# Slots, load order and late tables in layer 0 of an eight-core flow-matching step

## The chip, the cores and the metric

The kernel is one program for the 8 cores of one Trainium2 chip. Each core works alone on its own 1536 tokens, with its own copy of the weights in HBM; nothing is exchanged. The metric is device time in microseconds of the slowest core. The compute engines of a core are TensorE (PE), VectorE (DVE), ScalarE (ACT) and GpSimd (POOL). SyncE (SP) only issues transfers, and POOL issues others through a queue of its own.

## What is computed

A four-layer backbone on 1024 features. Layers 0 and 2 mix with attention, layers 1 and 3 with a convolution module, and each is followed by a squared-ReLU MLP. Every sub-layer is conditioned by shift, scale and gate vectors that come from a small product (adaLN).

```python
def adaln(cond, w, b):                     # six modulation vectors
    m = jax.nn.silu(cond) @ w + b
    return jnp.split(m, 6, axis=-1)

for l in range(DEPTH):                     # xp context tokens, xs latent tokens
    sh1, sc1, g1, sh2, sc2, g2 = adaln(c, w_ada[l], b_ada[l])
    hp = modulate(rms_norm(xp, norm_g[l, 0]), sh1c, sc1c)
    hs = modulate(rms_norm(xs, norm_g[l, 0]), sh1, sc1)
    if l % 2 == 0:
        yp, kp, vp = na_context(hp, w_qkv[i], w_o[i])
        ys = na_latent(hs, cache_k[:, i], cache_v[:, i], w_qkv[i], w_o[i], rpb[i])
    else:
        yp, ys = conv_module(hp, ...), conv_module(hs, ...)
    xp, xs = xp + g1c * yp, xs + g1 * ys
    hp = modulate(rms_norm(xp, norm_g[l, 1]), sh2c, sc2c)
    hs = modulate(rms_norm(xs, norm_g[l, 1]), sh2, sc2)
    xp = xp + g2c * sq_relu_mlp(hp, w_up[l], w_down[l])
    xs = xs + g2 * sq_relu_mlp(hs, w_up[l], w_down[l])
```

The keys and values of the attention layers are outputs too.

## The kernel before

**Layout.** x stands transposed in SBUF (xTs), features on the partitions in 8 chunks, tokens in three tiles t = 0, 1, 2 of 512. hTs is its normed and modulated form in bf16. One region, `big`, holds in attention the values (Vb, bytes 0 to 24576), the attention output oT (24576 to 49152, 3072 bytes for each of the 8 head pairs), q and k of two head pairs, four staging buffers stg of 2 KB, and the cached keys and values ckT and cvb. Another, `scr`, holds six buffers for squares, two bias tables tab and the exponentials.

**Weights.** All weights but the conditioning ones of layers 1 to 3 are cut to pieces of 128 x 4096 values (2 MB of f32 in HBM, 1 MB of bf16 in SBUF), numbered in the order of use. They go through a ring of three slots. POOL issues each load (L1559) when the slot's former piece has been used, in the order of its own instruction stream: a load that waits holds up all that is behind it on POOL. In layer 0 twelve pieces carry the conditioning weights ("ada", j = 0 to 11). The product of each is 32 matmuls of 128x2 (L1027), and DVE adds the bias to give four of 48 columns of mods. Piece 3 completes the shift and scale of the first norm (coef), so no chunk of hTs can be written before it. The order is ada 0 to 3, qk 0, v 0, v 1, qk 1, ada 4, ada 5, qk 2, ada 6, ada 7, qk 3, ada 8, ada 9, o 0, o 1.

**The plan.** `make_plan` writes out five lists, one for each engine, with every instruction in its order and with the count of the semaphore that it waits for. Nothing is decided at run time. `Plan.bank` picks the PSUM bank that has been free longest. Work that may come later is put into `late` (row sums of the squares, with a lag in ticks) and `later` (the multiplies that norm a chunk), and `tick` or `want_normed` put it into the lists.

**The start.** SP loads vecs and x tile 0. ACT squares it (L1225), PE sums the rows with a matrix of ones (nsum, L1038), ACT forms the reciprocal root (L1240, L1246), DVE multiplies (L1416) and ACT scales, shifts and writes hTs (L1261). Then, for each tile t, attention's first part runs q and k projections (L1064) and four v products of 128 tokens (L1064), in tile 0 also those of head pair 1. Between the v products of tile t the squares and sums of tile t + 1 stand. k and v leave PSUM by a DVE copy to one of the four stg buffers (staged, L1440). From there POOL casts them to bf16 (L1576, L1582) and SP stores them in f32 (kv_store, L1679, 256 KB). A buffer may be written again when both are done.

**Attention's steps.** For 8 head pairs hp there are 16 steps each: scores on PE (L1097), bias addition on DVE (L1455), exponential on ACT (L1280, L1286, L1289), values and row sums on PE (L1125, L1128), and the division (L1297, L1302, L1463). Between them stands a stream of the q, k and v products that later head pairs need, nine matmuls for each two steps in head pairs 0 to 3. The conditioning products 4 to 9 are put between the steps by `ada_now`. A head pair's bias table is loaded when the table two before it has been used up.

These lines set the loads at the start and the three conditioning products ahead of the first projection:

```python
    for n in range(3):
        p.load_piece(n)
...
    def drop_piece(self, n):
        self.load_piece(self.place[n], ("products", self.count["products"]))
```

## Time and profile before

| what | us |
|---|---|
| median of 3 runs (lowest, highest) | 2459.48 (2456.74, 2461.28) |
| the profiled execution: its own time | 2459.26 |
| its span, core 5, the slowest | 2457.7 |
| spans of the other cores | 2443.3 to 2455.0 |
| PE busy on core 5 | 2319.0 (94%) |
| DVE, ACT, POOL busy | 1469.0, 1323.7, 278.8 |
| first matmul of the first MLP | 384.46 |

All eight cores have a mean granted clock of 0.983 to 0.985 of full speed. A timeline row gives the start in us from the start of the span, the duration, the engine, the line, the operation and in brackets how long the engine was idle before it and what released it. A transfer has an issue (by POOL or SP) and a landing, and the profile gives the time between them. Matmul rows of one group overlap a little, so that of 128x512 columns one takes 0.216 us from start to start at 2.4 GHz and 0.43 at 1.2 GHz.

### The profile page before, as it was taken

Reading aid. Unit: us, or ns where it says so; the run is one execution under the profiler, and the core shown is the slowest. Engines: PE = TensorE matmul, PEld = TensorE weight load, DVE = VectorE, ACT = ScalarE, POOL = GpSimd, SP = SyncE. Lnnn points to the kernel's source line nnn. Section 1 sums busy time; section 2 is a strip of 40 time slices with the busy share of each in tenths; the row PEclk is TensorE's granted clock in tenths of the full one; section 3 lists DMA queues with packets and bytes.
Section 4 is the critical chain, followed back from the end, with each engine's and each line's share of the span. In section 5 each row is a group of like instructions: output and inputs, shape, how many; then the busy total and the mean of one; then the engine's idle time right before and its main releaser. Section 6 shows DMA issues by size and latency. Waiting matters only on the chain.

```text
span 2457.7 us, 41660 instructions; the slowest of 8 cores (2443.3 to 2457.7 us)
## 1 busy us (share of the span) xinstructions
PE 2319.0 (94%) x14828; PEld 1094.9 (45%) x14828; DVE 1469.0 (60%) x2008; ACT 1323.7 (54%) x2106; POOL 278.8 (11%) x411
## 2 busy tenths in 40 slices
PE   2799989999999989999999998999999998999998
PEld 1344544444444534444444544444444454444443
DVE  1466766778446587769345776687853667532324
ACT  2455777657353577648244677674744446620324
POOL 2111101000001141100002110000000114000000
PEclk9899999999999989999999999999999998999999
DMA  9745716756323306596233442366641530232222
GB/s 185 167 107 126 142 36 113 129 105 110 61 44 73 65 18 107 97 147 121 48 65 110 109 103 44 69 110 105 108 71 19 98 65 18 52 52 52 52 52 103
DMA packets 74210, 212.44 MB, mean 86 GB/s; under 512 B 7436, under 2 KB 13708, under 8 KB 73880
## 3 DMA queue, kind: packets, MB, share of 16 engines
q0 software_dynamic: 49168, 169.30, 39.8%
q1 hardware_dynamic: 24840, 40.46, 4.9%
q8 instruction: 124, 2.03, 0.3%
q14 instruction: 78, 0.64, 0.1%
HBM read 332.73 MB, written 31.48 MB: 148 GB/s over the span
## 4 chain that ended last, share of the span: by engine, by line
PE 84%; DMA 5%; DVE 4%; ACT 3%; issue 3%; SPq 0%; POOL 0%; DVEq 0%; ACTq 0%; POOLq 0%
PE ps L1015 60%; PE ps L1064 12%; DMA ring<-wall 3%; PE ps L1146 3%; PE ps L1097 2%; PE ps L1125 2%; PE ps L1038 2%; PE ps L1128 2%; DVE scr L1455 2%; DMA xTs<-xT 1%; ACT hTs L1261 1%; DVE xTs L1425 1%; DMA scr<-big 1%; DVE big L1535 1%; PE ps L1182 0%
## 5 line engine op out<-in xcount | busy, mean ns | idle before, releaser
L1015 PE MATMUL ps<-hTs,ring 128*128 128x512 bf16 x4160 | 910.3, 379 | 13.4 <-ACT hTs L1261 7.6
L1015 PE MATMUL ps<-big,ring 128*128 128x512 bf16 x3072 | 678.7, 379 | 0.0
L1015 PEld LDWEIGHTS ps<-hTs,ring 128*128 128x128 bf16 x4160 | 406.4, 98 | 506.4 <-issue 21.8
L1015 PEld LDWEIGHTS ps<-big,ring 128*128 128x128 bf16 x3072 | 300.4, 98 | 361.3 <-issue 0.2
L1425 DVE SCALAR_TENSOR_TENSOR xTs<-ps,mod,xTs 128x512 f32<-128x512 f32 x288 | 213.7, 749 | 374.7 <-PE ps L1015 348.4
L1431 DVE TENSOR_TENSOR big<-big 128x512 bf16<-128x512 f32 x384 | 261.8, 690 | 173.0 <-ACT big L1270 168.0
L1270 ACT ACTIVATE big<-ps 128x512 f32<-128x512 f32 x384 | 224.1, 590 | 251.1 <-PE ps L1015 213.2
L1225 ACT ACTIVATE scr<-xTs 128x512 bf16<-128x512 f32 x200 | 121.6, 623 | 287.6 <-DVE xTs L1425 247.7
L1455 DVE SCALAR_TENSOR_TENSOR scr<-ps,vecs_s,scr 128x512 f32<-128x512 f32 (+1 forms) x320 | 194.8, 664 | 36.3 <-PE ps L1097 35.4
L1064 PE MATMUL ps<-hTs,ring 128*128 128x512 bf16 x768 | 193.8, 393 | 15.6 <-ACT hTs L1261 8.4
L1280 ACT ACTIVATE scr<-scr 128x1024 bf16<-128x1024 f32 (+1 forms) x160 | 147.2, 920 | 105.9 <-DVE scr L1455 105.9
L1215 ACT ACTIVATE ada_first<-ada_first 128x1024 f32<-128x1024 f32 x144 | 152.2, 1057 | 94.6 <-DVE ada_first L1399 73.8
L1559 POOL DMA_DIRECT2D ring<-wall x104 | 74.5, 717 | 1086.0 <-PE ps L1015 518.7
L1215 ACT ACTIVATE big<-big 128x1024 f32<-128x1024 f32 x144 | 152.2, 1057 | 76.4 <-DVE big L1399 73.4
L1399 DVE TENSOR_TENSOR ada_first<-big,scond_r 128x1024 f32<-128x1024 bf16 x144 | 175.5, 1219 | 21.9 <-DMA big<-wada 21.3
L1399 DVE TENSOR_TENSOR big<-big,scond_r 128x1024 f32<-128x1024 bf16 x144 | 175.5, 1219 | 0.0
L1416 DVE TENSOR_TENSOR scr<-xTs,ps 128x512 f32<-128x512 f32 x216 | 138.3, 683 | 47.4 <-ACT ps L1246 43.1
L1261 ACT ACTIVATE hTs<-scr,mod,coef 128x512 bf16<-128x512 f32 x192 | 141.5, 803 | 32.6 <-DVE scr L1416 32.6
L1125 PE MATMUL ps<-scr,big 128*64 128x256 bf16 (+3 forms) x1024 | 118.4, 275 | 1.9 <-ACT scr L1280 1.4
L1064 PEld LDWEIGHTS ps<-hTs,ring 128*128 128x128 bf16 x768 | 69.8, 100 | 110.4 <-issue 45.4
L1128 PE MATMUL ps<-scr,onesb 128*64 128x256 bf16 (+3 forms) x1024 | 113.8, 269 | 0.0
L1440 DVE COPY big<-ps 128x512 f32<-128x512 f32 x96 | 66.0, 687 | 74.7 <-PE ps L1064 65.0
(94 smaller groups left out, 1898.5 us busy)
## 6 DMA issues: line engine op xcount, KB each, us to landing
ring<-wall POOLq DMA_DIRECT2D x104, 1024.0 KB, 10.4
big<-wada POOLq DMA_DIRECT2D x72, 512.0 KB, 6.8
kTo<-big SPq DMA_DIRECT2D x48, 256.0 KB, 2.6
vo<-big SPq DMA_DIRECT2D x48, 256.0 KB, 2.1
scr<-tabs POOLq DMA_DIRECT2D x16, 736.0 KB, 8.6
yT<-scr SPq DMA_DIRECT2D x24, 256.0 KB, 2.1
xTs<-xT POOLq DMA_DIRECT2D x2, 2048.0 KB, 30.5
scr<-big SPq DMA_DIRECT2D x64, 54.0 KB, 7.3
```

The costliest lines, as they stand in the source:

```text
L1015: ins = e.matmul(ps[b], lhsT=wv[:, kc, fc * fw:(fc + 1) * fw], rhs=src[:, kc, t * 512:(t + 1) * 512], start=(kc == 0), stop=(kc == nk - 1))
L1064: ins = e.matmul(ps[b], lhsT=lhsT, rhs=rhs, start=(kc == 0), stop=(kc == 7))
L1125: e.matmul(ps[b][64 * par:64 * par + 64, c0:c0 + n], lhsT=src[:, c, h * 64:(h + 1) * 64], rhs=pt[:, par, o:o + n], start=first, stop=True, ...
L1128: ins = e.matmul(ps[b][64 * par:64 * par + 64, 256 + c0:256 + c0 + n], lhsT=ones_b[:, 0:64], rhs=pt[:, par, o:o + n], start=False, stop=Tr ...
L1215: e.activation(out=ada_p[r % 2], in_=ada_p[r % 2], func=AF.Copy, accum_out=ada_acc[:, j % 2, 2 * (h % 2) + c, s_:s_ + 1]).then_inc(sems["a ...
L1261: e.activation(out=hT[:, c, t * 512:(t + 1) * 512], in_=ntmp[m % 3][:, :], func=AF.Identity, scale=coefs[l % 2][:, k, c, s_:s_ + 1], bias= ...
L1270: e.activation(out=relu_t[u % 3][:, :], in_=ps[b], func=AF.Relu).then_inc(sems["relu"], 1)
L1280: e.activation(out=pT[k % 4][:, :, 0:n], in_=zb[z % 2][:, :, 0:n], func=AF.Exp).then_inc(sems["probs"], 1)
L1399: e.tensor_tensor(out=ada_p[r % 2], in0=ada_w[h % 2][:, c, :], in1=scond_r[:, s_, :], op=ALU.mult).then_inc(sems["ada_mul"], 1)
L1425: e.scalar_tensor_tensor(out=out, in0=in0, scalar=mods[l % 2][:, g0 + fch, s_:s_ + 1], in1=out, op0=ALU.mult, op1=ALU.add).then_inc(sems[" ...
L1431: e.tensor_tensor(out=hid[:, (j % 4) * 4 + fc, t * 512:(t + 1) * 512], in0=relu_t[u % 3][:, :], in1=relu_t[u % 3][:, :], op=ALU.mult).then ...
L1455: e.scalar_tensor_tensor(out=zb[z % 2][:, :, o:o + n], in0=two[:, :, o:o + n], scalar=V("gate", 1, c * 4 + blk), in1=tab[hp % 2][:, :, o0: ...
```

## The change

The change moves loads and products of layer 0 up to the end of its attention. No computation is added or removed.

1. **Three more slots.** `ring` gets three more entries, places 3 to 5, of 8192 bytes each. They lie in the region of `big` that oT fills head pair by head pair. Place 3 covers head pairs 0 to 2, place 4 head pairs 2 to 5, place 5 from the third block of head pair 5 on. `drop_piece` asks for a successor only in places 0 to 2.
2. **The first loads.** Ada 0 to 2 go to places 3 to 5, ada 3 to ring 0, qk 0 to ring 1, then x tile 1, v 0 to ring 2, x tile 2, all at once at the start and with no wait. All four first conditioning products stand behind tile 0's eight row sums. The row sums of tile 1 stand in one block ahead of tile 0's v products.
3. **Tables late.** Tab 0, ck and cv are asked for in tile 1, behind its q and k projections, v 1 at the start of tile 2, tab 1 within tile 2. cst and wr, which only layer 1 uses, come behind attention.
4. **Six conditioning pieces.** Ada 4 goes to place 4 and ada 5 to place 5, asked for at the end of tile 2. Ada 6 and then ada 7 follow in place 5. Ada 8 and 9 still use the ring, and qk 3 now stands ahead of ada 7 in the order of pieces. The six products stand at (head pair, step) (1,3), (1,11), (3,3), (4,3), (5,3) and (6,3), where they stood at (1,9), (2,1), (3,9), (4,1), (5,9) and (6,1).

```diff
--- before.py
+++ after.py
@@ -244,7 +244,8 @@
         return n
 
     def drop_piece(self, n):
-        self.load_piece(self.place[n], ("products", self.count["products"]))
+        if self.place[n] < 3:
+            self.load_piece(self.place[n], ("products", self.count["products"]))
 
     def tick(self, rate=1):
         for it in self.late:
@@ -294,11 +295,14 @@
     p = Plan()
     at = p.at
     del PLAN[:]
-    for n in range(3):
-        p.load_piece(n)
+    p.add("pool", "pool_const", "ones", ())
+    for place in (3, 4, 5, 0, 1):
+        p.load_piece(place)
     p.add("sp", "ld_vecs", "vecs", (), by=16)
     p.add("sp", "ld_x0", "x", (0,), by=16)
-    p.add("pool", "pool_const", "ones", ())
+    p.add("pool", "ld_x1", "x", (1,), by=16)
+    p.load_piece(2)
+    p.add("pool", "ld_x2", "x", (2,), by=16)
     p.add("pool", "pool_const", "sel", ())
     p.add("act", "cond", "cond", ())
 
@@ -343,14 +347,15 @@
                 if h in (7, 19):
                     p.add("dve", "mods", "coef", (l, h // 12))
 
-    def ada_piece(lo=0, hi=8):
+    def ada_piece(lo=0, hi=8, drop=True):
         if not ada:
             return
         l, j = ada.pop(0)
         b, freed = p.bank(lo, hi)
         n = p.take_piece("ada", l, j)
         p.add("pe", "products", "ada", (l, j), n, b, freed)
-        p.drop_piece(n)
+        if drop:
+            p.drop_piece(n)
         p.freed[b] = p.add("dve", "mods", "mods", (l, j), b)
         if j in (3, 9):
             p.add("dve", "mods", "coef", (l, j // 6))
@@ -471,13 +476,14 @@
         p.add("pool", "ld_tab0", "tab", (i, 0), ended, by=16)
         p.add("pool", "ld_ck", "ck", (i,), by=16)
         p.add("pool", "ld_cv", "cv", (i,), by=16)
-        p.add("pool", "ld_tab1", "tab", (i, 1), None, by=16)
-
-    def attention(l, arriving=None):
+        if l:
+            p.add("pool", "ld_tab1", "tab", (i, 1), None, by=16)
+
+    def attention(l, arriving=None, room=None):
         i = l // 2
         pieces = {}
-        for what in (("qk", 0), ("v", 0), ("v", 1), ("qk", 1), ("ada",), ("ada",), ("qk", 2), ("ada",), ("ada",),
-                     ("qk", 3), ("ada",), ("ada",), ("o", 0), ("o", 1)):
+        for what in (("qk", 0), ("v", 0), ("v", 1), ("qk", 1), ("ada",), ("ada",), ("qk", 2), ("ada",),
+                     ("qk", 3), ("ada",), ("ada",), ("ada",), ("o", 0), ("o", 1)):
             if what[0] != "ada":
                 pieces[what] = p.take_piece(what[0], l, what[1])
             elif l == 0:
@@ -541,11 +547,25 @@
                 parts += [proj(0, 1, 0), proj(1, 1, 0)]
             parts += [vprod(0, blk) for blk in range(4 * t, 4 * t + 4)]
             for g, part in enumerate(parts):
-                if arriving and t < 2 and g >= len(parts) - 4:
+                if l == 0 and (t, g) == (1, 2):
+                    attention_tables(0)
+                if l == 0 and (t, g) == (2, 0):
+                    p.load_piece(0, room)
+                if l == 0 and (t, g) == (2, 3):
+                    p.add("pool", "ld_tab1", "tab", (i, 1), None, by=16)
+                if arriving and t == 0 and g == 4:
+                    for c in range(8):
+                        norm_chunk(arriving, c, 1, at["x", 1], 1)
+                    while p.late:
+                        p.tick(0)
+                if arriving and t == 1 and g >= len(parts) - 4:
                     for c in range(8 - 2 * (len(parts) - g), 10 - 2 * (len(parts) - g)):
                         norm_chunk(arriving, c, t + 1, at["x", t + 1], 2)
                 whole(part)
         p.drop_piece(pieces["v", 0])
+        if l == 0:
+            for place in (4, 5):
+                p.load_piece(place, room)
         p.held.update(range(6))
 
         def ada_now():
@@ -554,6 +574,8 @@
                 b, freed = p.bank(6, 8)
                 p.add("pe", "products", "ada", (la, ja), n, b, freed)
                 p.drop_piece(n)
+                if p.place[n] == 5 and len(pieces["adas"]) > 2:
+                    p.load_piece(5, ("products", p.count["products"]))
                 p.freed[b] = p.add("dve", "mods", "mods", (la, ja), b)
                 if ja in (3, 9):
                     p.add("dve", "mods", "coef", (la, ja // 6))
@@ -635,9 +657,7 @@
                 done, begin, total = 0, 0, 8 * len(stream)
                 span = 16 if hp < 6 else 12
                 pos = 0
-                if hp >= 2 and hp % 2 == 0:
-                    ada_now()
-            if hp % 2 == 1 and s == 9:
+            if (hp, s) in ((1, 3), (1, 11), (3, 3), (4, 3), (5, 3), (6, 3)):
                 ada_now()
             if hp == 7 and s == 5:
                 stream = [oprod(fch, 2, 6, 8) for fch in range(8)]
@@ -679,6 +699,9 @@
         sums(127)
         finish(127)
         p.held.difference_update(range(6))
+        if l == 0:
+            p.add("pool", "ld_cst", "cst", (), by=16)
+            p.add("pool", "ld_wr", "wr", (0,), None, by=16)
         ctx = norm_begin(l, 1)
         for fch in range(8):
             p.late.append([2, lambda fch=fch: norm_sum(ctx, fch, 2, None)])
@@ -861,22 +884,16 @@
     ctx0 = norm_begin(0, 0)
     ada.extend((0, j) for j in range(12))
     for c in range(8):
-        norm_chunk(ctx0, c, 0, at["x", 0], 2)
-        p.tick(0)
-        if c in (4, 5):
-            ada_piece()
+        norm_chunk(ctx0, c, 0, at["x", 0], 1)
     while p.late:
         p.tick(0)
-    p.add("pool", "ld_x1", "x", (1,), by=16)
-    ada_piece()
-    p.add("pool", "ld_x2", "x", (2,), by=16)
-    attention_tables(0)
-    ada_piece()
-    p.add("pool", "ld_cst", "cst", (), by=16)
-    p.add("pool", "ld_wr", "wr", (0,), None, by=16)
+    for _ in range(3):
+        ada_piece()
+    ada_piece(drop=False)
+    room = ("products", p.count["products"])
     for l in range(DEPTH):
         if l % 2 == 0:
-            attention(l, ctx0 if l == 0 else None)
+            attention(l, ctx0 if l == 0 else None, room)
         else:
             conv(l)
         mlp(l, (2, 0, 1) if l % 2 == 0 else (0, 1, 2))
@@ -931,6 +948,7 @@
     asked = nc.alloc_sbuf_tensor("asked", [128, 1], F32)
     ring = [nc.alloc_sbuf_tensor(f"ring{i}", [128, 4096], BF16) for i in range(3)]
     big = nc.alloc_sbuf_tensor("big", [128, 77824], U8)
+    ring += [big[:, 24576 + 8192 * n:32768 + 8192 * n].bitcast(BF16) for n in range(3)]
     scr = nc.alloc_sbuf_tensor("scr", [128, 30208], U8)
     psum = nc.alloc_psum_tensor("ps", [128, 4096], F32)
     ps = [psum[:, 512 * i:512 * i + 512] for i in range(8)]
```

POOL at the start, before: 12 rows from the first load on. `wall` holds the pieces, `tabs` the bias tables.

```order
L1559 DMA ring<-wall 128x2x2048 x3
L1590 MEMSET onesb 128x128
L1592 MEMSET sel 128x128
L1559 DMA ring<-wall 128x2x2048 x2
L1586 DMA xTs<-xT 128x8x512
L1559 DMA ring<-wall 128x2x2048
L1586 DMA xTs<-xT 128x8x512
L1603 DMA scr<-tabs 128x2x1472
L1606 DMA big<-ckT 128x8x256
L1609 DMA big<-cv 128x2x1024
L1603 DMA scr<-tabs 128x2x1472
L1559 DMA ring<-wall 128x2x2048
```

and in the changed program, from the same place:

```order
L1608 MEMSET onesb 128x128
L1577 DMA big<-wall 128x2x2048 x3
L1577 DMA ring<-wall 128x2x2048 x2
L1604 DMA xTs<-xT 128x8x512
L1577 DMA ring<-wall 128x2x2048
L1604 DMA xTs<-xT 128x8x512
L1610 MEMSET sel 128x128
L1594 CAST big<-big 128x512 x2
L1600 CAST big<-big 128x512 x4
L1594 CAST big<-big 128x512
L1621 DMA scr<-tabs 128x2x1472
L1624 DMA big<-ckT 128x8x256
```

Five transfers more stand ahead of the first wait for a product, and those of tab 0, ck and cv have gone behind seven casts.

PE at the start, before. L1027 are the conditioning products, L1038 the row sums, L1064 the projections and v products.

```order
L1038 MATMUL ps<-scr,onesb 128x512 x4
L1027 MATMUL ps<-scond,ring 128x2 x32
L1038 MATMUL ps<-scr,onesb 128x512
L1027 MATMUL ps<-scond,ring 128x2 x32
L1038 MATMUL ps<-scr,onesb 128x512 x3
L1027 MATMUL ps<-scond,ring 128x2 x64
L1064 MATMUL ps<-hTs,ring 128x512 x32
L1064 MATMUL ps<-ring,hTs 128x512 x16
L1038 MATMUL ps<-scr,onesb 128x512 x2
```

and in the changed program (L1045, L1056, L1082 are the same lines):

```order
L1056 MATMUL ps<-scr,onesb 128x512 x8
L1045 MATMUL ps<-scond,big 128x2 x96
L1045 MATMUL ps<-scond,ring 128x2 x32
L1082 MATMUL ps<-hTs,ring 128x512 x32
L1056 MATMUL ps<-scr,onesb 128x512 x8
L1082 MATMUL ps<-ring,hTs 128x512 x32
L1082 MATMUL ps<-hTs,ring 128x512 x16
```

The conditioning products have moved behind the row sums, and eight row sums ahead of all v products of tile 0.

POOL from the end of tile 2 into head pair 1, with slots and waits, before:

```order
L1582 CAST big<-big 128x512 [waits staged] x4
L1559 DMA ring2<-wall 128x2x2048 [waits products]
L1576 CAST big<-big 128x512 [waits staged] x2
L1582 CAST big<-big 128x512 [waits staged] x3
L1576 CAST big<-big 128x512 [waits staged]
L1603 DMA scr<-tabs 128x2x1472 [waits biased]
L1559 DMA ring1<-wall 128x2x2048 [waits products]
L1576 CAST big<-big 128x512 [waits staged] x2
L1559 DMA ring1<-wall 128x2x2048 [waits products]
```

and in the changed program, where `big<-wall` is a load to a spare slot:

```order
L1600 CAST big<-big 128x512 [waits staged] x3
L1577 DMA ring2<-wall 128x2x2048 [waits products]
L1577 DMA big<-wall 128x2x2048 x2
L1594 CAST big<-big 128x512 [waits staged] x2
L1600 CAST big<-big 128x512 [waits staged] x3
L1594 CAST big<-big 128x512 [waits staged]
L1621 DMA scr<-tabs 128x2x1472 [waits biased]
L1577 DMA ring1<-wall 128x2x2048 [waits products]
L1594 CAST big<-big 128x512 [waits staged] x2
L1600 CAST big<-big 128x512 [waits staged]
L1577 DMA big<-wall 128x2x2048 [waits products]
```

Two loads to spare slots now stand right behind that for ring2 and ahead of head pair 0's casts. Before, the load for ada 4 was the ring1 load behind a table that waits for `biased`.

## Rows read from the trace of the kernel before

**Rows 1.** Waits of PE in 0:450 us: who waited <- for whom: total us, times, longest

```profile
PE ps L1027 <- DMA ring<-wall: 17.5, 3, 9.4
...
PE ps L1027 <- DVE big L1374: 1.6, 2, 0.8
```

**Rows 2.** Timeline of PE: start us, us, instructions [idle before <-releaser]

```profile
48.72 9.75 PE L1064 MATMUL ps<-hTs,ring 128*128 128x512 bf16 x32 [5.40 <-DMA ring<-wall]
...
63.09 5.94 PE L1064 MATMUL ps<-ring,hTs 128*128 128x512 bf16 x16 [4.62 <-DMA ring<-wall]
...
77.90 0.44 PE L1064 MATMUL ps<-hTs,ring 128*128 128x512 bf16 x1 [3.69 <-ACT hTs L1261]
...
85.79 3.62 PE L1064 MATMUL ps<-ring,hTs 128*128 128x512 bf16 x16
...
99.00 7.75 PE L1064 MATMUL ps<-hTs,ring 128*128 128x512 bf16 x16 [4.41 <-ACT hTs L1261]
...
113.58 0.61 PE L1097 MATMUL ps<-big 64*128 64x256 bf16 x8
...
138.24 1.67 PE L1064 MATMUL ps<-hTs,ring 128*128 128x512 bf16 x7
```

**Rows 3.** Timeline of PE in attention, head pairs 1 and 3, same columns

```profile
150.60 0.50 PE L1097 MATMUL ps<-big 64*128 64x128 bf16 x6
...
154.08 0.61 PE L1097 MATMUL ps<-big 64*128 64x256 bf16 x10
...
161.67 0.99 PE L1027 MATMUL ps<-scond,ring 128*128 128x2 bf16 x32 [4.26 <-DMA ring<-wall]
...
162.60 0.71 PE L1097 MATMUL ps<-big 64*128 64x128 bf16 x6
...
167.98 0.61 PE L1097 MATMUL ps<-big 64*128 64x256 bf16 x8
...
226.09 0.99 PE L1027 MATMUL ps<-scond,ring 128*128 128x2 bf16 x32 [3.91 <-DMA ring<-wall]
```

**Rows 4.** Time to landing, single issues at 3.12, 30.10, 31.38, 32.09, 33.52, 34.21, 43.88 us

```profile
ring<-wall POOLq DMA_DIRECT2D x1, 1024.0 KB, 28.7
...
ring<-wall POOLq DMA_DIRECT2D x1, 1024.0 KB, 12.1
...
ring<-wall POOLq DMA_DIRECT2D x1, 1024.0 KB, 17.1
...
xTs<-xT POOLq DMA_DIRECT2D x1, 2048.0 KB, 24.5
...
ring<-wall POOLq DMA_DIRECT2D x1, 1024.0 KB, 29.3
...
xTs<-xT POOLq DMA_DIRECT2D x1, 2048.0 KB, 36.4
...
ring<-wall POOLq DMA_DIRECT2D x1, 1024.0 KB, 55.8
```

**Rows 5.** Timeline of ACT: squares of tile 0, normed tile 0

```profile
25.80 4.28 ACT L1225 ACTIVATE scr<-xTs 128x512 bf16<-128x512 f32 x8 [20.30 <-DMA xTs<-xT]
...
44.65 5.76 ACT L1261 ACTIVATE hTs<-scr,mod,coef 128x512 bf16<-128x512 f32 x8 [9.76 <-DVE scr L1416]
```

**Rows 6.** Timeline of DVE (96.66) and of SyncE's queue (107.75)

```profile
96.66 0.69 DVE L1440 COPY big<-ps 128x512 f32<-128x512 f32 x1 [4.16 <-DMA kTo<-big]
...
107.75 0.33 SPq L1679 DMA_DIRECT2D kTo<-big  x1
```

**Rows 7.** Time to landing of single stores, issued at 86.96 and 107.75 us

```profile
kTo<-big SPq DMA_DIRECT2D x1, 256.0 KB, 9.6
...
kTo<-big SPq DMA_DIRECT2D x1, 256.0 KB, 2.0
```

**Rows 8.** Chain of waits, 140 to 235 us: start us, us, what

```profile
146.16 15.27 DMA ring<-wall
```

**Rows 9.** Timeline of ACT on core 2: squares of tile 0

```profile
32.57 4.26 ACT L1225 ACTIVATE scr<-xTs 128x512 bf16<-128x512 f32 x8 [27.45 <-DMA xTs<-xT]
```

## The prediction

> **What bounds the kernel now.** The reading starts with the table above: one execution of 2457.7 us on the slowest core, number 5. Its profiled run took 2459.26 us, so 1.6 us lie around the span, and the median of the runs shown is 2459.48; I sum against 2459.26 and carry the result over unchanged. TensorE is busy 94% of the span, so time can only be won where TensorE stands still or runs at its lower clock. All that is edited lies in the first 390 us. The waits of TensorE there show two kinds of idle time that loads cause: three waits of the conditioning products (L1027) for a ring slot to be filled, 17.5 us together [rows 1], and two of the projections, 5.40 and 4.62 us [rows 2]. The timeline shows that the one of 9.4 us and the two of the projections come before 64 us, and the two others, 4.26 and 3.91 us, in the middle of attention [rows 3].
>
> What sets the early ones is one transfer queue, POOL's. Landing times are issue plus time to landing [rows 4]: the third piece lands at 31.8, then conditioning piece 3 at 42.2, the first qk piece at 48.5, x tile 1 at 56.6, the v piece at 62.9, x tile 2 at 70.7. A piece takes 6.2 us when another is queued ahead of it (48.5 - 42.2 = 6.3, 62.9 - 56.6 = 6.2), an x tile 8.2 and 7.8. Piece 3 took 10.4 after its forerunner: it was asked for only at 30.1, when piece 0 had been used, so 4.2 us of the queue's time are lost there. The rest of the order costs more: x tile 2 lands at 70.7 and then tables, ck, cv and the second v piece follow.
>
> **The start, in the changed kernel.** Six pieces and both x tiles are asked for at once (order of POOL). The chain by the landings: pieces 0 to 2 as before, piece 3 at 31.8 + 6.2 = 38.0, qk at 44.2, x tile 1 at 52.4, v at 58.6, x tile 2 at 66.4.
>
> The first projection needs qk and the normed tile 0. The first normed chunk stood 2.5 us behind the landing of piece 3 (44.65 against 42.2) and the eight took 5.8 [rows 5], so the last is there at 38.0 + 2.5 + 5.8 = 46.3, while TensorE, which starts at 44.3 and takes 0.43 us for each of the first matmuls, needs it at 47.3. The four projections take from 44.3 to 54.1, as before (9.75) [rows 2]. Now come the eight row sums of tile 1, which stood between the v products before. Their squares start at 52.4 and take 0.54 each (eight in 4.28) [rows 5], to 56.7, so the sums end at 57.0, behind x and not behind TensorE, and cost nothing: the v piece is there only at 58.6. This is where they are covered, and if x tile 1 came after 54 + 4 us they would cost what it is late.
>
> The 32 v products of tile 0 took 63.09 to 74.2 with 1.8 us of sums among them [rows 2], 9.3 us net after a cold start, and at the high clock twice 3.62 = 7.2. The idle time ahead of them is now some 1.6 us and not 4.6, and no row shows what the clock does then: between 7.2 and 9.3 I take the middle, 8.3, as neither row is nearer. They end at 66.9. Tile 1's multiplies now stand in VectorE's order behind the first v eviction, not behind the last, so its normed chunks come from about 62 to 68.5, while TensorE is busy. The wait of 3.69 us at 77.90 goes, and so does the slow start behind it: tile 1 took from 77.90 to 94.6, 16.7 us, of it 7.9 for the first 16 matmuls, where 16 at the high clock take 3.62 [rows 2]. That makes 12.4, and I add 0.4 for the last chunk: tile 1 ends at 79.7. Tile 2 is normed as before, only after tile 1's last product, so its wait stays. Its 4.41 us held about 0.7 of an eviction that waited for a store [rows 6]; I take the 3.69 of tile 1: 83.4. From there to the first scores 14.6 us as before (99.00 to 113.58) [rows 2]: **98.0 in place of 113.6**.
>
> **What is late next.** The tables are now asked for late, at about 73 us (behind tile 1's k cast on POOL). Five transfers (tab, ck, cv, tab, the second v piece) landed 29.1 us after x tile 2 before (70.7 to 99.7) [rows 4]. Started at 74 they end at 103, ck and cv, second and third, before 92; scores want ck at 98.0, the second qk piece, asked for at 100 and landing by 110, was first used 24.7 us after the first scores (138.24) [rows 2], so now at 122.7, and the second v piece some 10 us ahead of it. All hidden, by 5 us or more. But the queue is now full between 74 and 120 us, where it was empty from 103 on, and stores go slower beside it: a 256 KB store took 9.6 us in a full queue and 2.0 in an empty one [rows 7]. VectorE's evictions share four staging buffers, each free when its store has landed. The last v eviction of tile 2 waits for the k store issued 5.8 us before the first scores (107.75 [rows 6] against 113.58): 92.2 + 9.6 = 101.8, where it could start at 98.3. VectorE is in order, and the bias additions behind it feed the exponentials, so **3.5 us** of this reach TensorE. Bounds: 0 (a store of 2.0 us) and 5; the long store is nearer, since the second v piece and a table lie beside it. The start is worth 113.6 - 98.0 - 3.5 = **12.1 us**.
>
> The Trainium skill ("DMA: Bandwidth & Descriptors", section on the anatomy of one DMA on the gpsimd path) fits a transfer as 2.0 us plus its bytes over 436e3. By that 256 KB take 2.6 us, whatever is queued. The trace agrees in the empty queue (2.0) and not in the full one (9.6). By the page nothing would wait here, and the sum would be 2431.7.
>
> **Attention's two gaps.** Pieces for the conditioning products 4 and 5 are loaded to slots 4 and 5 before attention's steps, asked for at about 100 us, landing near 115 and 121. They are used in the second head pair, from about 130 on. Products 6 and 7 use slot 5 again, asked for 40 us and more ahead; 8 and 9 ring slots that are freed a head pair ahead, asked for about 30 us ahead, where the load that TensorE waited for took 15.27 [rows 8]. So the waits of 4.26 and 3.91 us go. After the first the same kind of step took 5.38 us (162.60 to 167.98) against 3.48 (150.60 to 154.08) [rows 3]: 1.9 more at the low clock; I take as much for the second, which is an estimate from the first. Together 4.26 + 3.91 + 1.9 + 1.9 = **12.0 us**. In these head pairs TensorE is the bound, so nothing gives it back. The six products themselves move, none is removed. Each takes the older of two banks, and twice that wait cost 0.8 [rows 1]. In their new places the older bank was finished one matmul before in two of six (second and fourth head pair), in the others six or more matmuls before: again 2 x 0.8, bounds 0 and 6 x 0.8, change 0 with bounds -1.6 and +3.2.
>
> What else moves: cst and wr go behind attention, 200 us ahead of their use, to a queue that is empty; two POOL issues of 0.7 us fall between casts that are wanted a head pair later; the ring slots in the MLP are renamed, in the same order. All nothing, since each has tens of us of cover; if it failed, a cast late by 0.7 costs 0.7.
>
> Sum: 2459.26 - 12.1 - 12.0 = 2435.2, so **2435 us**.
>
> **Rivals.** (B) The stores don't hold VectorE up and the v products start at the high clock. For it speaks that four stores overlap, against it the 4.16 us for which VectorE did wait for such a store [rows 6]. It gives 3.5 + 1 more: 2431. The page's fit above leads to the same side. (C) The gaps in attention stay, because a load is still asked for late: POOL is in order, and before, the load for product 4 was asked for only at 146.16 us [rows 8], in POOL's order behind a table that waits for the first head pair's last bias additions. Against it: the new loads for 4 and 5 stand ahead of that wait. Only the start then counts: 2459.3 - 12.1 = 2447. (D) The x tile comes late. On core 2 tile 0 was there only at 32.6 [rows 9] with three pieces beside it. With six, SyncE's tile could lose more; up to 36 us it is hidden behind piece 3, behind that each us costs one. At 42 us the start gives 6 less: 2441. (E) On the other side: the full queue makes stores so slow that the four staging buffers set the pace. A tile has five of them at one per 1.73 us at best, so from a store time of 6.9 us on they bind in a long run. If a store took 21.6 us, twice and more what the trace shows, tile 1's last eviction would come at 72 + 21.6 = 93.6 in place of 79, and tile 2's last another 21.6 behind its k store, at about 106 + 21.6 = 128, which is 14 us later than before where 12 are won in attention, and the second head pair adds about 4: 2465. It decides above 20 us per store; the largest stores here are about half of that. (F) The change does not do what it says, because the early requests can't be queued: POOL would stand until descriptors are free. Before, nine transfers were outstanding at 38 us without a stall, now eight. Then 2457.
>
> **How the numbers follow.** Chances: forecast 0.62, B 0.12, C 0.08, D 0.11, E 0.03, F 0.04. The bounds of the forecast itself: the start between 8.6 and 17, the gaps between 8.2 (the waits without the clock) and 12.2, the banks -1.6 to +3.2, which gives 2430 to 2445 without all extremes at once. With B and D inside and C cut off in its upper half, the range 2427 to 2446 holds 8 in 10. A measurement of this kernel can tell about 0.2% (4.9 us) from none: faster by more 0.93, within it 0.04, slower 0.03.
>
> **What would show it.** First projection at 44 to 45 us, first scores at 98; the L1027 waits for loads gone, at most one left before 40 us; VectorE with one idle stretch of 2 to 5 us before an eviction near 100 us, put down to a kTo store; first MLP matmul 24 us earlier than at 384. Wrong would be: a wait of TensorE for ring or ckT behind 60 us, POOL issues of the first eight loads spread over more than 10 us, or time that changes behind 390 us.

## The result, and the profile after

The changed kernel took **2438.39 us** in the median of 4 runs (2437.36 to 2440.53), the kernel before 2459.48 in the median of 3 (2456.74 to 2461.28). The ratio is 0.9916, with a 95% interval of 0.9899 to 0.9933. Measured again on the chip of a later experiment it was 2439.39, ratio 0.9918 (0.9905 to 0.9931). So it is faster by about 21 us, 0.8%. 2435 was forecast, with 2427 to 2446 as the range. In some runs of either kernel, and of the experiments below, the cores of one die show a lower granted clock and a longer time, and every time and ratio in this document is of the other runs alone.

The page of the profiled execution, which took 2437.36 us and whose slowest core is now number 6:

```profile
span 2435.8 us, 41429 instructions; the slowest of 8 cores (2421.5 to 2435.8 us)
...
PE 2293.7 (94%) x14603; PEld 1094.7 (45%) x14828; DVE 1469.3 (60%) x2008; ACT 1321.5 (54%) x2106; POOL 278.1 (11%) x411
```

The waits of TensorE in the first 450 us (who waited <- for whom: total us, times, longest), which answer to [rows 1]:

```profile
PE ps L1045 <- DMA ring<-wall: 5.6, 1, 5.6
...
PE ps L1082 <- DMA ring<-wall: 2.1, 1, 2.1
...
PE ps L1082 <- ACT hTs L1279: 10.5, 7, 5.5
...
PE ps L1045 <- DVE big L1458: 1.7, 2, 0.9
```

Three waits for ring slots, 17.5 us, have become one of 5.6 us at the start (for piece 3). The two in attention are gone. The wait for the older bank stayed what it was, 1.7 us in two waits. The timeline of TensorE (start us, us, instructions, [idle before <- releaser]) answers to [rows 2]:

```profile
46.48 8.24 PE L1082 MATMUL ps<-hTs,ring 128*128 128x512 bf16 x31 [5.51 <-ACT hTs L1279]
...
54.55 3.04 PE L1056 MATMUL ps<-scr,onesb 128*128 128x512 bf16 x8
...
59.68 8.65 PE L1082 MATMUL ps<-ring,hTs 128*128 128x512 bf16 x31 [2.09 <-DMA ring<-wall]
...
68.17 1.63 PE L1082 MATMUL ps<-hTs,ring 128*128 128x512 bf16 x6
...
70.12 0.38 PE L1082 MATMUL ps<-hTs,ring 128*128 128x512 bf16 x1 [0.33 <-ACT hTs L1279]
...
84.95 0.38 PE L1082 MATMUL ps<-hTs,ring 128*128 128x512 bf16 x1 [3.39 <-ACT hTs L1279]
...
100.67 0.61 PE L1115 MATMUL ps<-big 64*128 64x256 bf16 x8
...
103.76 0.54 PE L1115 MATMUL ps<-big 64*128 64x256 bf16 x4 [0.95 <-DVE scr L1473]
...
105.64 2.71 PE L1082 MATMUL ps<-hTs,ring 128*128 128x512 bf16 x8 [0.33 <-issue]
```

The group at 46.48 lacks one of its 32 matmuls in the record. The qk piece landed at 45.9, so the first projection came at about 46, very likely released by that piece and not by ScalarE. On core 5, whose group has all 32, the same wait (4.80 us, to 44.67) is put down to the piece.

The eight row sums of tile 1 (54.55) now stand ahead of the v products (59.68), which still wait 2.09 us for their piece. The wait of 3.69 us in front of tile 1 has shrunk to pieces of 0.33 (70.12). The wait in front of tile 2 stayed, 3.39 us (84.95). The first scores come at 100.67 in place of 113.58. The scores that need bias additions wait 0.95 us for VectorE (103.76), where they waited 0.31 in the kernel before:

```profile
116.05 0.40 PE L1097 MATMUL ps<-big 64*128 64x256 bf16 x4 [0.31 <-DVE scr L1455]
```

Behind that wait TensorE's granted clock is 0.50 from 104 to 107 us, and eight matmuls take 2.71 us (105.64) where at full clock nine took 2.12. Time to landing of the first loads, issued at 3.15, 3.86, 4.57, 5.28, 6.19 and 6.88 us, against [rows 4], and below them that of the k store of tile 2, issued at 94.83, against [rows 7]:

```profile
big<-wall POOLq DMA_DIRECT2D x1, 1024.0 KB, 29.8
...
ring<-wall POOLq DMA_DIRECT2D x1, 1024.0 KB, 36.0
...
ring<-wall POOLq DMA_DIRECT2D x1, 1024.0 KB, 41.3
...
xTs<-xT POOLq DMA_DIRECT2D x1, 2048.0 KB, 47.4
...
ring<-wall POOLq DMA_DIRECT2D x1, 1024.0 KB, 53.2
...
xTs<-xT POOLq DMA_DIRECT2D x1, 2048.0 KB, 59.2
...
kTo<-big SPq DMA_DIRECT2D x1, 256.0 KB, 6.7
```

They land at 33.0, 39.8, 45.9, 52.7, 59.4 and 66.1 us: piece 2, piece 3, qk 0, x tile 1, v 0, x tile 2. The store took 6.7 us, and the last v eviction of tile 2 waited for it (VectorE's timeline, against [rows 6]):

```profile
101.61 0.69 DVE L1458 COPY big<-ps 128x512 f32<-128x512 f32 x1 [1.67 <-DMA kTo<-big]
```

On cores 1, 2 and 5 the store took 8.8 to 10.1 us and the same wait is longer, 3.8 to 5.1 us. Core 2, VectorE's timeline:

```profile
102.31 0.69 DVE L1458 COPY big<-ps 128x512 f32<-128x512 f32 x1 [5.12 <-DMA kTo<-big]
```

and TensorE's on core 2, first what that wait becomes there, then the longest wait of layer 2, for its first v piece:

```profile
104.46 0.61 PE L1115 MATMUL ps<-big 64*128 64x256 bf16 x4 [4.41 <-DVE scr L1473]
...
1258.21 4.00 PE L1082 MATMUL ps<-ring,hTs 128*128 128x512 bf16 x9 [5.26 <-DMA ring<-wall]
```

Read in each core's timeline, three stretches tell where the time went:

| us, cores 0 to 7 | before | after |
|---|---|---|
| start to first scores | 113.9 111.6 119.3 109.4 111.8 113.6 111.5 109.4 | 96.2 98.6 97.9 97.1 96.0 99.1 100.7 96.8 |
| first scores to first MLP matmul | 270.0 268.9 267.9 266.6 267.3 270.7 270.3 269.4 | 259.9 263.1 265.2 259.1 259.5 264.2 261.6 258.9 |
| from there to the end | 2071.2 2067.4 2065.0 2067.3 2070.1 2073.4 2070.5 2066.7 | 2067.4 2072.9 2069.9 2065.3 2067.6 2070.9 2073.6 2068.4 |

Slowest core against slowest core (5 before, 6 after) that is -12.9, -9.1 and +0.2 us: 21.9 together. Attention now has two kinds of cores: some of 259 to 260 us and some of 262 to 265. VectorE waited for the k store on seven of the eight, but on cores 0, 3 and 7 for 1.0 to 1.7 us only. On core 3 TensorE's wait behind it was 0.96 us, as on core 6, but the granted clock stayed at 1.00. From the first scores to the fourth conditioning product core 3 took 35.0 us and core 6 36.6, where core 7 took 34.4 and core 2 41.1. Behind the first MLP matmul nothing of the change is to be seen, but cores differ by 8 us there in either kernel.

### The profile page after: what moved, and what is told of

Same layout as the page of the kernel before. It is cut to its first block, busy times and chain, and to the rows that moved or that the text cites. A ratio compares the mean times of both kernels' runs of the same rounds, so it can differ in the third digit from the quotient of the medians.

```text
span 2435.8 us, 41429 instructions; the slowest of 8 cores (2421.5 to 2435.8 us)
## 1 busy us (share of the span) xinstructions
PE 2293.7 (94%) x14603; PEld 1094.7 (45%) x14828; DVE 1469.3 (60%) x2008; ACT 1321.5 (54%) x2106; POOL 278.1 (11%) x411
## 4 chain that ended last, share of the span: by engine, by line
PE 82%; issue 5%; DVE 5%; ACT 4%; DMA 3%; SPq 0%; DVEq 0%; ACTq 0%; POOL 0%; another core or an unknown queue 0%; POOLq 0%
PE ps L1033 61%; PE ps L1082 11%; PE ps L1164 3%; PE ps L1115 2%; DMA ring<-wall 2%; PE ps L1143 2%; DVE scr L1473 2%; PE ps L1056 2%; PE ps L1146 1%; DVE big L1553 1%; DVE xTs L1443 1%; ACT hTs L1279 1%; DMA scr<-big 0%; ACT scr L1315 0%; PE ps L1200 0%
## 5 line engine op out<-in xcount | busy, mean ns | idle before, releaser
L1033 PE MATMUL ps<-hTs,ring 128*128 128x512 bf16 x4076 | 906.3, 380 | 20.2 <-ACT hTs L1279 7.6
L1082 PE MATMUL ps<-hTs,ring 128*128 128x512 bf16 x722 | 180.9, 390 | 18.2 <-ACT hTs L1279 10.5
L1577 POOL DMA_DIRECT2D ring<-wall x97 | 69.4, 716 | 1046.8 <-PE ps L1033 539.6
L1082 PEld LDWEIGHTS ps<-hTs,ring 128*128 128x128 bf16 x768 | 69.6, 100 | 102.6 <-issue 36.9
L1056 PE MATMUL ps<-scr,onesb 128*128 128x512 bf16 x197 | 72.1, 387 | 35.8 <-ACT scr L1243 34.6
```

The costliest lines, as they stand in the source:

```text
L1033: ins = e.matmul(ps[b], lhsT=wv[:, kc, fc * fw:(fc + 1) * fw], rhs=src[:, kc, t * 512:(t + 1) * 512], start=(kc == 0), stop=(kc == nk - 1))
L1082: ins = e.matmul(ps[b], lhsT=lhsT, rhs=rhs, start=(kc == 0), stop=(kc == 7))
```

## The experiments

The theory: the start gains some 12 us by the order of loads and sums, attention 12 us by the two gaps that the spare slots close, and the full queue gives 1 to 5 us back by a store that VectorE waits for. "Attention" below is the second row of the table. Each time is the median, the ratio is to the kernel before on the same chip (2459.37 us for the first four experiments, 2458.87 for the next four, 2455.28 for the last three).

**The start alone.** Conditioning pieces 4 to 9 go through the ring again, in the order and at the places of the kernel before.

```diff
...
         p.drop_piece(pieces["v", 0])
-        if l == 0:
-            for place in (4, 5):
-                p.load_piece(place, room)
...
-                if p.place[n] == 5 and len(pieces["adas"]) > 2:
-                    p.load_piece(5, ("products", p.count["products"]))
...
-            if (hp, s) in ((1, 3), (1, 11), (3, 3), (4, 3), (5, 3), (6, 3)):
+                if hp >= 2 and hp % 2 == 0:
+                    ada_now()
+            if hp % 2 == 1 and s == 9:
                 ada_now()
```

> The changed kernel with its new start and late tables, but conditioning pieces 4 to 9 go through the three-slot ring again, at their old places between attention's steps. Theory (the gain is the start's 12 us plus the two gaps' 12 us, and the slots in attention's output region bring the second): first scores near 98 to 100 us as in the changed kernel, two waits of the conditioning products for a ring load come back in attention, 3.5 to 4.5 us each and 1.9 of low clock behind each, total 2450 (2447 to 2453). Rival (the gaps were only a late consequence of the old start, since POOL's queue was clogged by tables): the waits stay small without spare slots, total 2438 to 2442.

2449.78 us, ratio 0.996 (0.9945 to 0.9975): 11.4 above the changed kernel. Both waits are back, on every core. Those of the slowest, number 1, are these (TensorE's timeline), the first longer than the 3.5 to 4.5 us that were expected:

```profile
154.96 0.99 PE L1042 MATMUL ps<-scond,ring 128*128 128x2 bf16 x32 [6.45 <-DMA ring<-wall]
...
220.16 0.99 PE L1042 MATMUL ps<-scond,ring 128*128 128x2 bf16 x32 [4.22 <-DMA ring<-wall]
```

First scores at 98.0 to 100.4 us. The store wait stays on most cores (3.2 to 4.4 us on five). The rival, that the gaps were a consequence of the old start, falls.

**The gaps alone.** The kernel before with slots 4 and 5 and the new places of the six products. The start is the old one.

```diff
...
         p.drop_piece(pieces["v", 0])
+        if l == 0:
+            for place in (4, 5):
+                p.load_piece(place)
         p.held.update(range(6))
...
+                if p.place[n] == 5 and len(pieces["adas"]) > 2:
+                    p.load_piece(5, ("products", p.count["products"]))
...
-            if hp % 2 == 1 and s == 9:
+            if (hp, s) in ((1, 3), (1, 11), (3, 3), (4, 3), (5, 3), (6, 3)):
                 ada_now()
...
```

> The kernel before with its old start and early tables, but with slots 4 and 5 for conditioning pieces 4 to 7 and the six products at the new places. Theory: first scores at about 113 us as before, no ring wait in attention, attention 10 to 12 us shorter, total 2448 (2445 to 2451). Rival (the places of the products, not the loads, cost or gain: the older bank is waited for): waits of L1027's successor for VectorE grow to 3 us or more and the total is above 2452.

2450.82 us, ratio 0.9967 (0.9956 to 0.9977), at the edge of what was expected. Attention takes 258.5 to 259.2 us on all eight cores, 8 to 12 less than before. No eviction near the first scores waits for a store. VectorE's wait at the end of tile 1, ahead of them, is there as in the kernel before (4.2 to 5.8 us here, 2.9 to 4.7 there). TensorE's waits in the first 450 us: the one of 8.7 us is the old one at the start, and that for the older bank (L1445) costs 1.7 us, as everywhere:

```profile
PE ps L1032 <- DMA ring<-wall: 8.7, 1, 8.7
...
PE ps L1069 <- DMA ring<-wall: 4.0, 1, 4.0
...
PE ps L1032 <- DVE big L1445: 1.7, 2, 0.9
```

So the slots close their gaps without the new start too. The two halves add up as far as can be told. Against 2459.37 for the kernel before, measured with both, the start alone gives 9.6 us (2459.37 - 2449.78) and the gaps alone 8.6 (2459.37 - 2450.82). Together that is 18.1, and the whole change gave 21.1 (2459.48 - 2438.39). The 3 us between them lie within the intervals of the ratios.

**Stores cut.** What the store wait costs: the stores of layer 0 write 64 of the 512 columns.

```diff
-                e.dma_start(out=dst, in_=stg[s % 4][:, :]) ...
+                part = slice(0, 64 if (k_at or v_at)[0] == 0 else 512)
+                e.dma_start(out=dst[:, part], in_=stg[s % 4][:, part]) ...
```

> The changed kernel, but layer 0's stores of k and v write only 64 of the 512 columns of each staged block (part of two outputs is left out). Theory (on cores 1, 2, 5 and 6 the last v eviction of tile 2 waited 1.7 to 5 us for a k store in a full transfer queue, and the low clock behind that cost more): the wait goes on all cores, scores to fourth conditioning product takes 34.9 us on all cores as it did on cores 0, 3, 4 and 7 of the changed kernel, total 2433 (2430 to 2435). Rival (the cores that are 10 us longer are so for a cause behind attention, and the store wait is hidden): 2437 to 2439.

2435.59 us, ratio 0.9911 (0.989 to 0.9933). Attention takes 258.5 to 259.2 us on all eight cores, so the mechanism is as the theory says: what is above 259 on a core is the store. From the first scores to the fourth conditioning product all eight now take 34.4 us. Even a cut k store was waited for on cores 1 and 2, 1.03 us, without effect (core 2, VectorE):

```profile
98.93 0.69 DVE L1458 COPY big<-ps 128x512 f32<-128x512 f32 x1 [1.03 <-DMA kTo<-big]
```

But the time moved by less than can be told. The slowest cores of the profiled run were 0 and 5, with 2075.8 and 2074.3 us behind the first MLP matmul. The maximum over eight cores is set there as much as by the store. The median lies between what the theory (2430 to 2435) and the rival (2437 to 2439) gave, 2.8 us below the changed kernel, and the ratio is the same within its interval. The mechanism is shown, its worth in the total is not.

**Sums spread.** Tile 1's sums go back between tile 0's v products.

```diff
-                if arriving and t == 0 and g == 4:
-                    for c in range(8):
-                        norm_chunk(arriving, c, 1, at["x", 1], 1)
-                    while p.late:
-                        p.tick(0)
-                if arriving and t == 1 and g >= len(parts) - 4:
+                if arriving and t < 2 and g >= len(parts) - 4:
```

> The changed kernel with tile 1's squares and row sums put back between tile 0's v products, two after each. Theory: TensorE again waits 3.4 to 3.7 us for the normed tile 1 and starts it at the low clock, in place of 0.7 us in three pieces, so first scores come 5 to 7 us later, total 2443 to 2445. Rival (tile 0's v products start at 59 us either way and VectorE and ScalarE have the same work before tile 2, so the wait only moves): first scores within 2 us, total 2438 to 2440.

2448.38 us, ratio 0.9956 (0.9942 to 0.997): 10 us above the changed kernel, not 5 to 7. Slowest core, number 5, TensorE's timeline:

```profile
59.69 6.09 PE L1077 MATMUL ps<-ring,hTs 128*128 128x512 bf16 x16 [3.88 <-DMA ring<-wall]
...
74.65 0.38 PE L1077 MATMUL ps<-hTs,ring 128*128 128x512 bf16 x1 [3.68 <-ACT hTs L1274]
...
94.80 0.38 PE L1077 MATMUL ps<-hTs,ring 128*128 128x512 bf16 x1 [3.39 <-ACT hTs L1274]
...
109.92 0.61 PE L1110 MATMUL ps<-big 64*128 64x256 bf16 x8
```

The same core of the changed kernel:

```profile
58.12 8.64 PE L1082 MATMUL ps<-ring,hTs 128*128 128x512 bf16 x32 [2.07 <-DMA ring<-wall]
...
66.59 1.63 PE L1082 MATMUL ps<-hTs,ring 128*128 128x512 bf16 x6
...
83.38 0.38 PE L1082 MATMUL ps<-hTs,ring 128*128 128x512 bf16 x1 [3.39 <-ACT hTs L1279]
```

From the v products to tile 1 it takes 15.0 us (59.69 to 74.65) against 8.5 (58.12 to 66.59): the wait of 3.68, the sums themselves, 1.8, and the rest at the low clock. Tile 1 then takes 20.2 us to tile 2's start against 16.8. Another 1.6 us is that the v products started later. The expectation had counted the wait and the clock but had left out the sums, which are hidden in the changed kernel and bare here.

**The yardstick.** The changed kernel itself beside the next three.

> The changed kernel itself, as the yardstick for the three beside it on the same chip: 2438 (2436 to 2440), attention from the first scores to the first MLP matmul 259 to 265 us, longest on the cores where VectorE waits for a kTo store.

2439.39 us; attention 258.8 to 265.9 us, now with core 4 longest, and 259 us on cores 3 and 5. Which cores meet the store wait changes from run to run.

**Loads behind tile 2.**

```diff
...
-                if l == 0 and (t, g) == (2, 0):
-                    p.load_piece(0, room)
-                if l == 0 and (t, g) == (2, 3):
-                    p.add("pool", "ld_tab1", "tab", (i, 1), None, by=16)
...
                 whole(part)
+        if l == 0:
+            p.load_piece(0, room)
         p.drop_piece(pieces["v", 0])
+        if l == 0:
+            p.add("pool", "ld_tab1", "tab", (i, 1), None, by=16)
```

> The changed kernel, with the second v piece and table 1 asked for behind tile 2's products and not within tile 2, in the order v 1, qk 1, tab 1, ada 4, ada 5. Theory (the last v eviction of tile 2 waits for a store because the queue is full at 95 to 102 us): ck and cv are the last transfers ahead of the k store, so it lands in 2 to 4 us, no wait of VectorE for kTo near 100 us, attention 259 us on all cores, slowest core 2434 to 2436. Rival (what is asked for later is late: the second v piece is wanted some 15 us behind the first scores, table 1 some 28 behind, ada 4 some 35 behind): a new wait of TensorE or VectorE for one of them, 3 to 8 us, total 2439 to 2443.

2437.78 us, ratio 0.9912 (0.9898 to 0.9926), no difference from the yardstick that can be told, and between what theory and rival gave. The store wait is gone on every core, and a new one took its place on six, of 2.5 to 4.8 us, for the piece of the fourth conditioning product. On cores 0 and 4 VectorE also waited 1.5 to 1.6 us for a table. TensorE of the slowest core, number 0:

```profile
136.60 0.99 PE L1045 MATMUL ps<-scond,big 128*128 128x2 bf16 x32 [4.78 <-DMA big<-wall]
```

**Tables early.** Tables, ck and cv right behind x tile 2.

```diff
...
-        if l:
-            p.add("pool", "ld_tab1", "tab", (i, 1), None, by=16)
+        p.add("pool", "ld_tab1", "tab", (i, 1), None, by=16)
...
-                if l == 0 and (t, g) == (1, 2):
-                    attention_tables(0)
...
     room = ("products", p.count["products"])
+    attention_tables(0)
```

> The changed kernel, with tab 0, ck, cv and tab 1 asked for right behind x tile 2 at the start, as before. Theory (stores of tile 1 now run in a full queue until about 89 us, 8 to 10 us each in place of 2 to 4): VectorE waits for stores within tile 1, 3 to 5 us in all, the wait at tile 2's end goes or shrinks, so first scores 2 to 4 us later and attention 259 to 260, total 2437 to 2441. Rival (tables late was worth the largest part of the start): total 2445 or more.

2442.4 us, ratio 0.9932 (0.9918 to 0.9946): 3 us above the yardstick. The intervals of the two ratios overlap, but no run of the one (2440.24 to 2444.48) is as fast as the slowest of the other (2439.86). First scores at 102.6 to 104.9, attention 258.5 to 259.2. The wait has moved to tile 1, as the theory had it (slowest core, number 3, VectorE):

```profile
74.88 0.69 DVE L1454 COPY big<-ps 128x512 f32<-128x512 f32 x1 [1.46 <-DMA vo<-big]
...
80.94 0.69 DVE L1454 COPY big<-ps 128x512 f32<-128x512 f32 x1 [5.37 <-DMA vo<-big]
...
83.27 0.69 DVE L1454 COPY big<-ps 128x512 f32<-128x512 f32 x1 [1.64 <-DMA vo<-big]
...
86.70 0.69 DVE L1454 COPY big<-ps 128x512 f32<-128x512 f32 x1 [2.75 <-DMA vo<-big]
```

Four evictions of tile 1 are held up by v stores, 11.2 us together, where 3 to 5 were expected. TensorE then waits 7.2 to 9.5 us for the normed tile 2.

**Sums alone.** The kernel before with tile 1's sums in one block, loads and slots as before.

```diff
-                if arriving and t < 2 and g >= len(parts) - 4:
+                if arriving and t == 0 and g == 4:
+                    for c in range(8):
+                        norm_chunk(arriving, c, 1, at["x", 1], 1)
+                    while p.late:
+                        p.tick(0)
+                if arriving and t == 1 and g >= len(parts) - 4:
```

> The kernel before with one edit: tile 1's eight row sums stand in one block ahead of tile 0's v products; loads, slots and tables as before. The run with the sums put back in the changed kernel showed first scores 11 us later. Theory (the sums fit into the wait for the v piece also in the old order, since x tile 1 landed at 56.6 and the v piece at 62.9): first scores 8 to 11 us earlier, at 103 to 106, attention's two gaps as before, total 2449 to 2452. Rival (it needs the new load order): first scores within 3 us of before, total 2457 to 2460.

2454.9 us, ratio 0.9986 (0.9976 to 0.9996): between what the two expected. First scores came at 103.2 to 111.8. The wait for the v piece shrank and that for tile 1 went, but tile 2 waited longer, 8 to 12 us (core 3, the slowest; TensorE, then VectorE):

```profile
60.66 8.75 PE L1069 MATMUL ps<-ring,hTs 128*128 128x512 bf16 x32 [2.03 <-DMA ring<-wall]
...
93.28 8.95 PE L1069 MATMUL ps<-hTs,ring 128*128 128x512 bf16 x16 [11.78 <-ACT hTs L1266]
```

```profile
81.63 0.69 DVE L1445 COPY big<-ps 128x512 f32<-128x512 f32 x1 [7.78 <-DMA vo<-big]
```

With the tables' loads in the queue between 70 and 100 us, the evictions of tile 1, now some 12 us earlier on the slowest core, fall into it and wait for stores: the k store of tile 1 took 12.5 to 17.3 us. The block of sums gives 4.0 us here (2458.87 - 2454.9), and 10.0 beside the new loads and late tables (2448.38 - 2438.39, "sums spread"). Part of what it wins depends on the other edits. That it is the late tables among them is read from these waits, and no run has the late tables alone.

**First loads gated.** Do the first loads gain because the queue's idle time at the start is closed? Here conditioning piece 3 and all behind it wait until five row sums of tile 0 are done.

```diff
     p.add("pool", "pool_const", "ones", ())
-    for place in (3, 4, 5, 0, 1):
+    p.add("pool", "pool_const", "sel", ())
+    for place in (3, 4, 5):
         p.load_piece(place)
+    for place in (0, 1):
+        p.load_piece(place, ("products", 5))
...
```

> The changed kernel, but the loads of conditioning piece 3 and of all behind it on POOL wait at the start until five row sums of tile 0 are done (about 30 us), as they waited for slots before. Theory (POOL's transfer queue stands idle for some 4 us then, and everything behind lands that much later): first projection at 49 to 50, first scores 4 us later than in the changed kernel, at 101 to 104, total 2442 to 2444. Rival (the queue's work is bounded by what all cores draw together, so what is asked for earlier only waits longer): no difference above 1.5 us, total 2438 to 2440.

2438.49 us, ratio 0.9925 (0.9909 to 0.9941). The theory's 4 us did not come: the median is that of the changed kernel (2438.39 and 2439.39). By the ratios (0.9925 against 0.9916 and 0.9918) it is some 2 us above, since the kernel before took 2455.28 here, and the intervals overlap. The total is the one that the rival gave, 2438 to 2440. What the rival gave as the reason, what all cores draw together, no run here shows. On the slowest core, 7, piece 3 was issued at 29.82 and landed 11.2 us later,

```profile
ring<-wall POOLq DMA_DIRECT2D x1, 1024.0 KB, 11.2
```

at 41.0, behind 32.4 for its forerunner: 8.6 us, where the changed kernel took 6.9 and the kernel before 10.4. Some 2 us of the queue are lost, not 4, and the first projection came at 43.8 to 47.7 us on the eight cores, not at 49 to 50.

**Products later.** "Loads behind tile 2", with two conditioning products later.

```diff
...
-            if (hp, s) in ((1, 3), (1, 11), (3, 3), (4, 3), (5, 3), (6, 3)):
+            if (hp, s) in ((1, 11), (2, 3), (3, 3), (4, 3), (5, 3), (6, 3)):
```

> The run with the loads behind tile 2 had no store wait but a wait of 2.5 to 4.8 us of the fourth conditioning product, whose piece landed at 135 to 136. Here that product moves from (head pair 1, step 3) to (1,11) and the fifth from (1,11) to (2,3), all else as there. Theory (both waits are gone then): attention 258 to 259 us on all eight cores, slowest core 2433 to 2435, better than the changed kernel by 4. Rival (the slowest core is set by a wait in layer 2 that no edit here touches, and a core without a store wait was slowest before too): 2436 to 2438.

2433.27 us, ratio 0.9904 (0.989 to 0.9918), as expected. Attention takes 258.5 to 259.2 us on all cores, with neither wait. The ratio lies below that of the changed kernel (0.9918), but the intervals overlap, and the kernel before itself took 3.6 us less on this chip (2455.28 against 2458.87). The mechanism is shown, the gain of some 3 us is likely.

**Tile 2's sums together.** "Products later", with the row sums of tile 2 in two blocks of four as well.

```diff
...
-                if arriving and t == 1 and g >= len(parts) - 4:
-                    for c in range(8 - 2 * (len(parts) - g), 10 - 2 * (len(parts) - g)):
-                        norm_chunk(arriving, c, t + 1, at["x", t + 1], 2)
+                if arriving and t == 1 and g in (2, 3):
+                    for c in range(4 * g - 8, 4 * g - 4):
+                        norm_chunk(arriving, c, 2, at["x", 2], 1)
```

> As the run before, and tile 2's row sums are also put together: four behind the first and four behind the second v product of tile 1, in place of two behind each and two at the end. Theory (what held for tile 1 holds for tile 2: its norm is then ready about when tile 1's last v product ends, so the wait of 3.39 us at 84 us goes, while the slow start partly stays since the chunks come one per 0.72 us): first scores 3 to 5 us earlier, at 93 to 96, total 2429 to 2432. Rival (tile 1's last two v evictions are now behind eight multiplies and stores bunch up, so VectorE waits for stores within tile 2): a wait for vo or kTo of 3 us or more and total 2434 or more.

2429.51 us, ratio 0.989 (0.9876 to 0.9904), as expected. The interval is clear of the kernel before, and just clear of the changed kernel as the yardstick has it (0.9905 to 0.9931). The rival's wait came as well, 1.4 to 3.0 us for a v store on four cores, but did not cost what it forecast. The wait of 3.39 us in front of tile 2 has become one of 0.33 per chunk, and the first scores come at 90.2 to 95.9 us (slowest core, number 0):

```profile
57.77 7.07 PE L1082 MATMUL ps<-ring,hTs 128*128 128x512 bf16 x31 [0.99 <-DMA ring<-wall]
...
73.58 1.03 PE L1056 MATMUL ps<-scr,onesb 128*128 128x512 bf16 x4
...
78.71 0.38 PE L1082 MATMUL ps<-hTs,ring 128*128 128x512 bf16 x1 [0.33 <-ACT hTs L1279]
...
91.88 0.61 PE L1115 MATMUL ps<-big 64*128 64x256 bf16 x8
```

## Why the prediction came true, and where it was off

**What bounds the kernel, and where.** Confirmed: all of the gain lies before the first MLP matmul (22.1 us on the slowest core, where 24 were forecast), none behind it.

**The landings.** The order came true, all but the last somewhat later than forecast: piece 3 39.8 against 38.0, qk 45.9 against 44.2, x tile 1 52.7 against 52.4, v 59.4 against 58.6, x tile 2 66.1 against 66.4. The step "4.2 us of the queue's time are lost there" was too large. The gate costs about 2 us of the queue and at most about 2 in the total, so the early request explains little of the gain. (Rows 4 give 62.8 and 70.6 for two landings that the prediction read as 62.9 and 70.7, which changes nothing.) The first projection was to come at 44 to 45 and came at about 46. It cost nothing, since the v piece was later still.

**The start.** 98.0 was forecast for the first scores, 96.0 to 100.7 measured, 100.7 on the slowest core. The block of sums ahead of the v products came out as put: hidden, 10 us worse when undone. On the slowest core four terms were mis-sized, together 2.5 of the 2.7 us. The v products started at 59.68, not 58.6, behind their piece. Tile 1 took 13.4 us against 12.8. Tile 2's wait was 3.39 against 3.69. And from tile 2 to the first scores it took 15.7 us (84.95 to 100.67) where 14.6 were carried over from the kernel before, where the wait ahead of it was longer and the chunks no longer came one by one. The middle value for the v products was right: 8.5 us (59.68 to 68.17) against 8.3, with the granted clock at 0.50 from 60 to 62 us.

**The store wait.** The right eviction waited for the right store. Forecast were 3.5 us with bounds 0 and 5. On the slowest core VectorE waited 1.67 and TensorE 0.95, since the k store took 6.7 us and not 9.6. The 3.5 were a wait alone, and the prediction put nothing for the clock behind it. On this core the clock was the larger part: 2.2 us were lost up to the fourth conditioning product (36.6 against 34.4), 0.6 of them by the longer wait. The store was issued at 94.83, landed at 101.5, and the eviction's turn had come at 99.94 (101.61 - 1.67), 5.1 us behind the issue where 6.1 were forecast. On core 2 it was 5.12 and 4.41, and 6.7 us were lost (41.1 against 34.4). Not forecast was that the cores differ by as much as the term itself and that the slowest is picked from them. The Trainium skill's fit ("DMA: Bandwidth & Descriptors", anatomy of one DMA on the gpsimd path) is one for transfers that GpSimd issues, and SyncE issues this store. Taken over to it the fit gives an estimate of 2.6 us, near the 2.0 of the empty queue and far from the 6.7 here.

**Attention's gaps.** 12.0 us were forecast. Undone they cost 11.4 in the total, alone they shorten attention by 8 to 12 on a core. On the slowest core of the changed kernel it is 11.4 (270.72 against 261.57 less the 2.21 of the store). The equal cost of the bank waits held (1.7 against 1.6 us). Rival (C) is excluded.

**The total.** The profiled run took 2437.36 us, 2.2 more than the sum of 2435.2. The first scores were 2.7 late, the store wait cost 1.3 less than forecast, the gaps gave 0.6 less and the rest of the span was 0.2 longer. So part of the closeness is luck: the start came later than forecast and the store wait cost less, and the two stood against each other, the clock behind the wait was not in the sum, and the quick store was that of the core which happened to be slowest. Rivals (B), (D), (E) and (F) did not come. For (D), the squares of tile 0 began at 24.6 to 26.8 us on all eight cores with the full queue beside them. For (F), the queue took all eight loads by 7.8 us, and its 2457 has no sum in the prediction. For (E), no store reached 12 us near tile 2. The stores did show the way that (E) thought of in two experiments, with k stores of 12 to 17 us: in a full queue four staging buffers hold VectorE up for 8 us and more.

Open is what makes cores differ behind the first MLP matmul, by up to 13 us in one run (2065.1 to 2078.1, "first loads gated"). One part is seen: layer 2's first v piece is waited for 5.3 us on core 2 and 2.2 on core 3. To the letter this is a sign of being wrong that the prediction named (a wait for the ring behind 60 us), but core 2 waited there in the kernel before too, 3.3 us, and the waits within layer 0 are gone. No experiment moved that load. Open is also why the same k store takes 6.2 to 6.7 us on five cores and 8.8 to 10.1 on three.

## What to carry to other kernels

When a transfer queue is both late and full, ask what is wanted first and let the rest wait, but check which stores run beside it: late tables were worth some 3 us here, and what they spared was evictions that share buffers with stores. Put small work that depends on an early transfer into the wait for a later one. One edit's worth can hang on another: the block of sums gave 4 us alone and 10 beside the new loads and late tables. A short wait can cost more than itself: behind 0.95 us of it the clock held on one core and stood at half for 3 us on another. With eight cores the time follows the slowest of them, so a mechanism is best read on every core.

## What was not expected of the hardware

The same 256 KB store took 2.0 us in an empty queue, and beside the same loads 6.2 to 6.7 us on five cores and 8.8 to 10.1 on three. Of two cores with the same wait of TensorE (0.95 and 0.96 us) one kept a granted clock of 1.00 and the other fell to 0.50. The squares of x tile 0, which wait for its landing, began between 24.5 and 32.6 us on the eight cores of one run of the kernel before, with the same transfers beside it.
